# Newton's odd heads on the other half of the array, their inverse kept in both halves, and a bank pair for the two products

## The chip, the cores and the metric

The kernel runs as one program on the eight cores of one Trainium2 chip, each core with its own rows and no exchange between them. The metric is the device time in microseconds of the slowest core, as the median of repeated runs. The clock of TensorE (PE) has two levels in the records, 1.2 and 2.4 GHz; "granted clock" is the mean as a share of 2.4 GHz.

## The reference

One inference step of a one-layer encoder that mixes RWKV-7 (8 heads of 64) and latent attention, followed by an MLP. What matters here is the recurrence of a head,

```
S = S * w_t + sa * (kk_t * a_t) + v_t * k_t        # sa = S @ -kk_t, outer products
y_t = S @ r_t
```

which the kernel computes in chunks of 64 rows. A chunk needs the inverse of a 64x64 triangular matrix A for each of the 8 heads. All else of the reference (projection, token shift, layer norms, attention, MLP) is computed as well, and the change does not touch it.

## The kernel before

Three phases follow each other: the prefix (`phase_mix` with `late` false), the core's own and sample rows (`late` true), and the MLP. The prefix is the first 461 us of the profiled execution. It walks through units u = 0 to 8: unit 0 has the 16 meta rows, the others 128 rows (two chunks of 64, one in each half of the partitions). Every core walks through all of them, since the state of its own rows needs all earlier ones.

The order is written out by hand in `prefix_iteration(i)`: every engine goes through the same list of steps, each step meaning something else on each engine. In one iteration the grams, Newton's products, and the scan of unit i stand between the preparation of unit i+1 (`latent`, `shift`, `lora`, `decay`, `keys`, `products`, `turn_b`, `turn_kt`), the projection of unit i+2 (nine parts of 8 matmuls, L654) and the layer norm and transpose of unit i+3 (`ln`, `ln_out`, `turn_h`). In the last iteration, i = 7, the projection of own columns takes the place of the nine parts (L1171 splits its weights).

Names used below, all for one unit:

- gram: XC (two banks) and A (two banks), L627, 48 matmuls. DVE masks them into X0, CM and IA (L1279, four operations, XC first).
- T(v) and X(v), v = 0 to 4, written T0, X0, T1 ...: Newton's products, 16 matmuls of 64x64 each (L645, `both_chunks`). T is X times I+A; DVE makes F = 2I - T (L1282), written F0 to F4; X(v) is F times X, and ACT copies it to XA (L930), which T(v+1) reads. The trace has two records for each fp32 matmul, so a product is 32 records. Chunk 0 works on rows 0 to 63 and writes partitions 0 to 63, chunk 1 on the other half: two of the four 64x64 quarters of the array.
- through (L766): 16 matmuls into Z, whose odd heads are written to the other half, so that all four quarters are used.
- scan, for each chunk c: Z (L635), turn_b (khT and BT, L614) in chunk 0 and turn_kt (KT) in chunk 1, SA and S (L781, L785, L795). SA(c) and S(c) take two banks at the start of L781.
- the shift: SyncE moves rows to `prev` by DMA, then DVE (L1203, L1204, L1206) and GpSimd (L1397 to L1400) work on them.

PSUM results of all these but Z and the projection go through `Jobs`, a ring of banks: `J` has four banks in the prefix, `small`. `fill` of job q waits until job q-4 was taken (copied out) and returns bank q mod 4; `take` waits for the matmuls. Newton's products and A take part in that ring. The jobs of one unit in the ring's order are XC, XC, A, A, T0, X0, T1, cT, loraT, X1, T2, dec, aaa, X2, T3, inc, total, X3, T4, X4, khT, BT, SA0, S0, KT, SA1, S1.

Of the kernel before, what the change touches and what calls it, by code (L numbers as in the profile page):

```python
# [9 lines left out]
I32 = mybir.dt.int32  # L10
ALU = mybir.AluOpType
# [3 lines left out]
P = 128  # L15
# [363 lines left out]
def phase_mix(nc, io, K, kept, late):  # L379


    with ExitStack() as ctx:
# [57 lines left out]
        else:  # L440
# [13 lines left out]
            keep = sb("keep", [P, OWN + 1])  # L454
# [43 lines left out]
        small = [psum(f"R{i}", [P, 512]) for i in range(4)]  # L498
        J = Jobs(S, small[0:3] if late else small, "mid")
        O = small[3][:, :].rearrange("p (k n) -> p k n", k=PAIRS)  # L500
# [7 lines left out]
        block = ctx.enter_context(nc.Block())  # L508

# [14 lines left out]
        def wait_turned(eng, u, name):  # L524

            if u >= UP:
                J.wait_taken(eng, (u, name))

# [81 lines left out]
        def _(pe):  # L610
# [6 lines left out]
            def gram(u, name, n):  # L617
                m = min(n, CHUNK)
                banks = [J.fill(pe, (u, name, g)) for g in range(2)]
                ends = [None, None]  # L620
                for x_, (lhs, rhs) in enumerate(grams[name]):
                    for k in range(PAIRS):
                        for ck in range(chunks_of(u)):
                            C = rows_of(n, ck)
                            for g in range(2):
                                r, at = slice(HD * g, HD * g + HD), CHUNK * (PAIRS * x_ + k)
                                ends[g] = pe.matmul(banks[g][C, at:at + m], lhs[r, k, C], rhs[r, k, C], start=True, stop=True)  # L627
                for g in range(2):
                    J.filled(ends[g], (u, name, g))
# [9 lines left out]
            def both_chunks(u, name, v, n, lhs, rhs):  # L639
# [6 lines left out]
                J.filled(last)  # L646

# [10 lines left out]
            for s, u, v in steps:  # L658
# [81 lines left out]
                if s == "newton_t":  # L740
# [7 lines left out]
                if s == "newton_x":  # L748
                    J.wait_taken(pe, (u, "T", v))
                    both_chunks(u, "X", v, n, F, XA if v else X0)  # L750
# [19 lines left out]
                if s == "scan_z":  # L770
                    if v == 0:
                        J.wait_taken(pe, (u, "X", LEVELS[n] - 1))
# [156 lines left out]
        def _(act):  # L929
            copy = lambda out, in_, **more: act.activation(out, in_, ACT.Copy, **more)  # L930
            if not late:
# [3 lines left out]
            for s, u, v in steps:  # L935
# [93 lines left out]
                if s == "newton_x":  # L1029
# [101 lines left out]
        def _(dve):  # L1131
# [24 lines left out]
            for s, u, v in steps:  # L1156
# [111 lines left out]
                if s in ("grams", "grams_q"):  # L1268
                    for name, dst, mask in ((("XC", XC, up_c), ("A", IA, low_c)) if s == "grams" else (("QP", QP if late else None, eq_c),)):
                        for g in range(2):  # L1270
# [9 lines left out]
                if s == "newton_t":  # L1280
# [662 lines left out]
```

## Time and profile before

| | us |
|---|---|
| median of 3 runs | 872.81 (870.43 to 873.13) |
| profiled execution, its own time | 870.2 |
| span of its slowest core (core 1) | 868.4 |
| spans of the eight cores | 851.8 to 868.4 |
| PE busy | 745.4 (86%) |
| DVE busy | 489.8 (56%) |
| ACT busy | 286.8 (33%) |
| GpSimd busy | 154.0 (18%) |
| granted clock of core 1, mean | 0.868 |

All rows below are of core 1. A row of the timeline has the start (us from the span's start), the time it took, the engine, the line of the kernel, the operation with what it writes and reads, the shape, and the count; what stands in brackets is the idle time of the engine before it and what ended it. The end of a matmul is modelled, so that rows of PE overlap by a little.

### The profile page before, as it was taken

How to read it: one execution, taken by the hardware profiler on the slowest of the kernel's cores; microseconds unless marked ns; L12 is line 12 of the kernel's file. 1: busy time of each engine (PE TensorE's matmuls, PEld its weight loads, DVE VectorE, ACT ScalarE, POOL GpSimd, SP SyncE). 2: the span in 40 equal slices, each digit the busy share in tenths (PEclk: the TensorE clock that was granted, in tenths of full speed). 3: DMA queues.
4: the chain of work that ended last, by engine and by line, in shares of the span. 5: the costliest groups of instructions: out<-in, count | busy, mean ns of one | idle time of the engine just before them, and what ended most of it. 6: DMA issues, size and time to landing. Idle time of an engine off the chain costs nothing. (4 is left out here: it accounts for less than half of the span.)

```text
span 868.4 us, 19238 instructions; the slowest of 8 cores (851.8 to 868.4 us)
## 1 busy us (share of the span) xinstructions
PE 745.4 (86%) x8267; PEld 587.7 (68%) x8267; DVE 489.8 (56%) x906; ACT 286.8 (33%) x540; POOL 154.0 (18%) x148
## 2 busy tenths in 40 slices
PE   5697989999999999984997978997986749999993
PEld 2375776777777777773666555755644749999993
DVE  6666747676666666634533463343242476885656
ACT  4213313232323233232322213233143415764440
POOL 1222312030303201112100160111000003772000
PEclk9896989999999999995898965597787868998997
DMA  8511010101010102005104400000004953996830
GB/s 265 165 34 52 2 53 2 54 2 53 3 53 3 30 2 77 3 2 170 60 1 124 100 2 2 2 2 2 1 1 145 291 160 108 274 281 210 274 115 28
DMA packets 40765, 69.63 MB, mean 80 GB/s; under 512 B 4084, under 2 KB 30772, under 8 KB 40680
## 3 DMA queue, kind: packets, MB, share of 16 engines
q1 hardware_dynamic: 40020, 68.06, 25.8%
q8 instruction: 66, 1.08, 0.5%
q10 hardware_dynamic: 660, 0.34, 0.1%
q14 instruction: 19, 0.16, 0.1%
HBM read 62.03 MB, written 1.25 MB: 73 GB/s over the span
## 5 line engine op out<-in xcount | busy, mean ns | idle before, releaser
L645 PEld LDWEIGHTS e_R<-k_work 64*64 64x64 f32 (+1 forms) x2336 | 77.5, 138 | 37.4 <-issue 17.2
L645 PE MATMUL e_R<-k_work 64*64 64x64 f32 (+1 forms) x2336 | 87.7, 225 | 12.0 <-DVE k_work L1282 8.5
L1612 PE MATMUL c_b<-c_xT,c_w_hi 128*128 128x288 f32 x320 | 86.5, 363 | 7.8 <-DVE k_work L1770 5.5
L1613 PE MATMUL c_b<-c_xT,c_w_lo 128*128 128x144 f32 x320 | 76.8, 240 | 0.0
L1612 PEld LDWEIGHTS c_b<-c_xT,c_w_hi 128*128 128x128 f32 x320 | 65.8, 206 | 8.3 <-DVE c_w_lo L1743 5.8
L1612 PE MATMUL c_b<-c_hid,c_w_hi 128*128 128x288 f32 x256 | 65.7, 352 | 1.8 <-POOL c_hid L1813 1.8
L930 ACT ACTIVATE k_work<-e_R 128x512 f32<-128x512 f32 (+4 forms) x74 | 37.9, 537 | 88.1 <-PE e_R L645 81.6
L1613 PEld LDWEIGHTS c_b<-c_xT,c_w_lo 128*128 128x128 f32 x320 | 66.6, 208 | 0.0
L654 PE MATMUL e_wide<-e_wh,e_hT_hi 128*128 128x480 f32 (+1 forms) x216 | 58.7, 416 | 7.1 <-ACT e_wh L930 4.9
L1813 POOL TENSOR_TENSOR c_hid<-k_work,c_hid 128x144 fp32r<-128x144 f32 x32 | 45.3, 1433 | 99.9 <-ACT c_hid L1702 99.7
L1613 PE MATMUL c_b<-c_hid,c_w_lo 128*128 128x144 f32 x256 | 60.1, 235 | 0.0
L654 PE MATMUL e_wide<-e_wl,e_hT_hi 128*128 128x480 f32 (+1 forms) x216 | 55.0, 396 | 5.3 <-DVE e_wl L606 4.6
L654 PE MATMUL e_wide<-e_wh,e_hT_lo 128*128 128x480 f32 (+1 forms) x216 | 56.4, 405 | 0.0
L1743 DVE TENSOR_TENSOR c_w_lo<-k_work,c_w_hi 128x2048 fp32r<-128x2048 f32 x18 | 41.3, 2293 | 23.8 <-ACT c_w_hi L1694 23.8
L1282 DVE SCALAR_TENSOR_TENSOR k_work<-e_R,k_const 128x512 f32<-128x512 f32 (+1 forms) x38 | 24.9, 655 | 52.4 <-PE e_R L645 52.2
L654 PEld LDWEIGHTS e_wide<-e_wh,e_hT_hi 128*128 128x128 f32 (+1 forms) x216 | 39.6, 193 | 17.8 <-issue 5.1
L1612 PEld LDWEIGHTS c_b<-c_hid,c_w_hi 128*128 128x128 f32 x256 | 50.2, 196 | 2.0 <-issue 2.0
L1613 PEld LDWEIGHTS c_b<-c_hid,c_w_lo 128*128 128x128 f32 x256 | 51.0, 199 | 0.0
L654 PEld LDWEIGHTS e_wide<-e_wl,e_hT_hi 128*128 128x128 f32 (+1 forms) x216 | 37.7, 183 | 14.4 <-DVE e_wl L606 5.1
L654 PEld LDWEIGHTS e_wide<-e_wh,e_hT_lo 128*128 128x128 f32 (+1 forms) x216 | 39.5, 191 | 9.2 <-issue 1.4
L1694 ACT ACTIVATE c_w_hi<-k_work 128x2048 fp32r<-128x2048 f32 x18 | 34.4, 1911 | 17.7 <-PE c_b L1613 17.1
L1289 DVE COPY k_work<-e_R 64x256 f32<-64x256 f32 (+1 forms) x30 | 12.6, 421 | 35.3 <-PE e_R L785 35.1
(402 smaller groups left out, 1392.4 us busy)
## 6 DMA issues: line engine op xcount, KB each, us to landing
k_work<-w_up SPq DMA_DIRECT2D x8, 1024.0 KB, 7.4
k_work<-w_down SPq DMA_DIRECT2D x8, 1024.0 KB, 5.6
k_work<-w_all SPq DMA_DIRECT2D x5, 960.0 KB, 14.2
e_own_raw<-w_own SPq DMA_DIRECT2D x4, 1024.0 KB, 6.5
k_ln<-w_up SPq DMA_DIRECT2D x4, 1024.0 KB, 8.8
k_cT<-w_up SPq DMA_DIRECT2D x4, 1024.0 KB, 8.0
k_ln<-w_down SPq DMA_DIRECT2D x4, 1024.0 KB, 5.6
k_cT<-w_down SPq DMA_DIRECT2D x4, 1024.0 KB, 5.5
```

What stands on the lines that cost most here:

```text
L645: last = pe.matmul(bank[C, CHUNK * h:CHUNK * h + m], lhs[C, h, 0:m], rhs[C, h, 0:m], start=True, stop=True)
L654: last = pe.matmul(bank[0:rows, 0:cols.stop - cols.start], lhs[:, k, 0:rows], rhs[:, k, cols], start=a == 0 and k == 0, stop=a == 2 and k ...
L930: copy = lambda out, in_, **more: act.activation(out, in_, ACT.Copy, **more)
L1282: J.taken(dve.scalar_tensor_tensor(F[0:n, :, 0:m], heads(bank[0:n, :])[:, :, 0:m], -1.0, twice_c[0:n, 0:m].unsqueeze(1).to_broadcast([n, H ...
L1289: last = dve.tensor_copy(by_pair(SA[R, :])[:, g], by_pair(bank[out_rows(n, v, g), :])[:, g])
L1612: pe.matmul(bank[:, 0:2 * MINE], hi, x_.rearrange("p a n -> p (a n)"), start=first, stop=False, skip_group_check=True)
L1613: return pe.matmul(bank[:, 0:MINE], lo, x_[:, 0, :], start=False, stop=last, skip_group_check=True)
L1694: act.activation(shaped(w_hi[q % SPLIT], q), shaped(raw[q % RAW], q), ACT.Copy).then_inc(S("w_hi"), 1)
L1743: dve.tensor_tensor(shaped(w_lo[q % SPLIT], q), shaped(raw[q % RAW], q), shaped(w_hi[q % SPLIT], q).bitcast(F32), ALU.subtract).then_inc(S ...
L1813: pool.tensor_tensor(hid[:, f, 1, :], act_out[f % 3][:, :], hid[:, f, 0, :].bitcast(F32), ALU.subtract)\
```

## The change

Four things change, in the prefix alone (`late` false).

1. Newton's products use all four quarters (`pair_product`). T of an odd head is written to the other partition half, so F of that head lies in the half opposite to its X. X(v) needs F and X in the same half: ACT keeps a copy `XD` of the odd heads' X with the halves exchanged (`copy_odd`, two ACTIVATE of 64x256). It is made of X0 at the step `grams`, after XC was masked, and of XA after each X(v) but the last.
2. A, T and X have a bank pair of their own, `pair`, two banks wide: even heads in one bank, odd heads in the other, and two jobs that take turns in the two halves of each bank's columns (`NJ`).
3. The ring `J` has two banks in place of four. `fill` of job q waits until job q-2 was taken. Its jobs are now XC, XC, cT, loraT, dec, aaa, inc, total, khT, BT, SA0, S0, KT, SA1, S1.
4. X(v) waits on a new semaphore, `odd_copied`. For units of 128 rows the F operation of DVE stays one instruction of 128x512; A's mask is still two of 128x256.

```diff
-        small = [psum(f"R{i}", [P, 512]) for i in range(4)]
+        small = [psum(f"R{i}", [P, 512]) for i in range(4 if late else 2)]
         J = Jobs(S, small[0:3] if late else small, "mid")
...
+            both = psum("pair", [P, 1024])[:, :].rearrange("p (g x k d) -> p g x k d", g=2, x=2, k=PAIRS)
+            NJ = Jobs(S, [both[:, :, x_] for x_ in range(2)], "pair")
...
+            def pair_product(u, name, v, n, lhs, rhs):
+
+                m, pair = min(n, CHUNK), NJ.fill(pe, (u, name, v))
+                for k in range(PAIRS):
+                    for ck in range(chunks_of(u)):
+                        for g in range(2):
+                            C = out_rows(n, ck, g) if name == "X" else rows_of(n, ck)
+                            to = rows_of(n, ck) if name == "X" else out_rows(n, ck, g)
+                            other = rhs[C, 2 * k + g, 0:m] if name == "T" or g == 0 or n < P else XD[C, k, 0:m]
+                            h = PAIRS * g + k if name == "X" else 2 * k + g
+                            last = pe.matmul(pair[to, g, k, 0:m], lhs[C, h, 0:m], other, start=True, stop=True)
+                NJ.filled(last)
...
+                if s == "newton_x" and not late:
+                    NJ.wait_taken(pe, (u, "T", v))
+                    if n == P:
+                        wait_copied(pe, u, v)
+                    pair_product(u, "X", v, n, F, XA if v else X0)
...
+            def copy_odd(m):
+
+                for c_ in range(2):
+                    last = copy(XD[rows_of(P, c_ ^ 1), :, :], halves_of(m)[rows_of(P, c_), 1])
+                last.then_inc(S("odd_copied"), 1)
...
+                if s == "grams" and not late and n == P:
+                    for g in range(2):
+                        J.wait_taken(act, (u, "XC", g))
+                    copy_odd(X0)
+                if s == "newton_x" and not late:
+                    m, pair = min(n, CHUNK), NJ.take(act, (u, "X", v))
+                    NJ.taken(copy(halves_of(XA)[0:n, :, :, 0:m], pair[0:n, :, :, 0:m]), (u, "X", v))
+                    if n == P and v < LEVELS[n] - 1:
+                        NJ.wait_taken(act, (u, "X", v))
+                        copy_odd(XA)
```

How the order moves. First PE in the scan of unit 1. `e_R0` to `e_R3` are the banks of the ring and `e_mid_taken0` to `e_mid_taken3` the semaphores on which their copies out are counted; L614 is khT, then BT; L781 opens SA and S, and the second L614 is KT. Before:

```order
L614 MATMUL e_R2<-k_const,k_work 128x128 [waits e_mid_taken2,e_khT_src]
...
L614 MATMUL e_R3<-k_const,k_work 128x128 [waits e_mid_taken3,e_BT_src]
...
L781 MATMUL e_R1<-e_p1,k_work 64x64 [waits e_mid_taken1,e_mid_taken0]
...
L785 MATMUL e_R0<-k_work 64x64 [waits e_zr_ready]
...
L614 MATMUL e_R2<-k_const,k_work 128x128 [waits e_mid_taken2,e_KT_src]
...
L781 MATMUL e_R0<-e_p1,k_work 64x64 [waits e_mid_taken0,e_mid_taken3]
```

And now (L626 is the old L614, L827 the old L781, L831 the old L785):

```order
L626 MATMUL e_R0<-k_const,k_work 128x128 [waits e_mid_taken0,e_khT_src]
...
L626 MATMUL e_R1<-k_const,k_work 128x128 [waits e_mid_taken1,e_BT_src]
...
L827 MATMUL e_R1<-e_p1,k_work 64x64 [waits e_mid_taken1,e_mid_taken0]
...
L831 MATMUL e_R0<-k_work 64x64 [waits e_zr_ready]
...
L626 MATMUL e_R0<-k_const,k_work 128x128 [waits e_mid_taken0,e_KT_src]
...
L827 MATMUL e_R0<-e_p1,k_work 64x64 [waits e_mid_taken0,e_mid_taken1]
```

The order of the matmuls is the same, but the first L827 now waits for the copies of khT and BT, which stand directly before it, and the second for the copy of KT.

Second, ACT around the start of the iteration of unit 2, from the last operation of unit 1's scan on. L976 at the 128x256 row is the square for the next unit's `latent`. Before:

```order
L930 ACTIVATE k_work<-e_R 128x512 [waits e_mid_filled2]
L930 ACTIVATE e_hT_hi<-e_wide 128x512 [waits e_front_filled0]
L930 ACTIVATE e_hT_hi<-e_wide 128x512 [waits e_front_filled1]
L976 ACTIVATE k_work<-k_p 128x256 [waits e_front_taken1,e_kk_ready,e_front_taken0]
L930 ACTIVATE k_work<-e_R 128x512 [waits e_mid_filled2]
L930 ACTIVATE e_p<-e_wide,e_keep 128x480 [waits e_state_ready,e_front_filled0]
```

And now, where the copy helper is L976 and the square L1029:

```order
L976 ACTIVATE k_work<-e_R 128x512 [waits e_mid_filled0]
L976 ACTIVATE e_hT_hi<-e_wide 128x512 [waits e_front_filled0]
L976 ACTIVATE e_hT_hi<-e_wide 128x512 [waits e_front_filled1]
L976 ACTIVATE e_XD<-k_work 64x256 [waits e_mid_taken0,e_mid_taken1]
L976 ACTIVATE e_XD<-k_work 64x256
L1029 ACTIVATE k_work<-k_p 128x256 [waits e_front_taken1,e_kk_ready,e_front_taken0]
L976 ACTIVATE k_work<-e_pair 128x2x4x64 [waits e_pair_filled0]
L976 ACTIVATE e_XD<-k_work 64x256 [waits e_pair_taken0]
L976 ACTIVATE e_XD<-k_work 64x256
L976 ACTIVATE e_p<-e_wide,e_keep 128x480 [waits e_state_ready,e_front_filled0]
```

Two copies that wait for the masked XC now stand ahead of the square, and two more behind each copy of X.

## Rows read from the trace of the kernel before

**Rows 1.** Busy us by stretch: PE, PEld, DVE, ACT, POOL, PEclk, DMA, GB/s
```profile
210.50:254.80 44.30, 42.71 (x691) 33.73 (x690) 29.75 (x62) 14.01 (x29) 8.26 (x9) 1.00 0.09 28
```

**Rows 2.** Timeline of PE, the iteration of unit 3
```profile
210.51 1.63 PE L627 MATMUL e_R<-k_work 64*64 64x64 f32 x96
...
214.14 1.15 PE L645 MATMUL e_R<-k_work 64*64 64x64 f32 x32
...
217.13 1.15 PE L645 MATMUL e_R<-k_work 64*64 64x64 f32 x32
...
222.72 1.15 PE L645 MATMUL e_R<-k_work 64*64 64x64 f32 x32
...
225.86 1.15 PE L645 MATMUL e_R<-k_work 64*64 64x64 f32 x32
...
238.76 0.63 PE L766 MATMUL e_ZY<-k_p,k_work 64*64 64x64 f32 x30
240.01 1.15 PE L645 MATMUL e_R<-k_work 64*64 64x64 f32 x32 [0.62 <-DVE k_work L1282]
...
244.67 0.68 PE L781 MATMUL e_R<-k_p,k_work 64*64 64x64 f32 x16
...
251.41 0.68 PE L781 MATMUL e_R<-k_p,k_work 64*64 64x64 f32 x16
```

**Rows 3.** Timeline of DVE, the same iteration
```profile
211.93 2.00 DVE L1279 COPY_PREDICATED k_work<-k_const,e_R 128x512 f32<-128x512 int32 x4
213.82 0.14 DVE L1149 TENSOR_SCALAR k_work<-k_work 128x1 f32<-128x1 f32 x1
...
215.68 0.68 DVE L1282 SCALAR_TENSOR_TENSOR k_work<-e_R,k_const 128x512 f32<-128x512 f32 x1
217.56 0.82 DVE L1203 TENSOR_TENSOR k_work<-k_work,e_p 128x640 f32<-128x640 f32 x1 [1.20 <-DMA k_work<-scratch_carry]
...
221.96 0.68 DVE L1282 SCALAR_TENSOR_TENSOR k_work<-e_R,k_const 128x512 f32<-128x512 f32 x1
...
234.17 0.69 DVE L1242 TENSOR_TENSOR k_work<-e_R,k_work 128x512 f32<-128x512 f32 x1 [0.42 <-PE e_R L719]
...
239.27 0.69 DVE L1282 SCALAR_TENSOR_TENSOR k_work<-e_R,k_const 128x512 f32<-128x512 f32 x1
...
244.34 0.69 DVE L1257 COPY k_work<-e_R 128x512 f32<-128x512 f32 x1
```

**Rows 4.** Timeline of ACT, the same iteration
```profile
211.12 0.41 ACT L976 ACTIVATE k_work<-e_p 128x256 f32<-128x256 f32 x1
...
224.95 0.86 ACT L930 ACTIVATE k_work<-e_R 64x256 f32<-64x256 f32 x2
...
244.78 1.09 ACT L930 ACTIVATE k_work<-e_R 128x512 f32<-128x512 f32 x2 [0.24 <-PE e_R L614]
...
251.80 0.60 ACT L930 ACTIVATE k_work<-e_R 128x512 f32<-128x512 f32 x1
```

**Rows 5.** Groups by line in 60 to 440 us: busy, mean ns, idle before
```profile
L930 ACT ACTIVATE k_work<-e_ZY 64x256 f32<-64x256 f32 x24 | 9.1, 379 | 12.0 <-PE e_ZY L635 11.7
```

**Rows 6.** Timeline of PE, the scan of the meta unit
```profile
110.48 1.11 PE L781 MATMUL e_R<-k_p,k_work 16*64 16x64 f32 x16 [2.12 <-DVE k_work L1257]
...
113.34 3.57 PE L654 MATMUL e_wide<-e_wh,e_hT_lo 128*128 128x480 f32 x8
...
117.65 1.99 PE L654 MATMUL e_wide<-e_wl,e_hT_hi 128*128 128x480 f32 x8
```

**Rows 7.** Timeline of PE, X0 of unit 6
```profile
350.90 1.15 PE L645 MATMUL e_R<-k_work 64*64 64x64 f32 x32 [1.29 <-DVE k_work L1282]
```

**Rows 8.** Timeline of PE, end of unit 6's scan and the next gram
```profile
386.52 0.51 PE L795 MATMUL e_R<-k_work 64*64 64x64 f32 x10 [1.04 <-DVE k_work L1289]
...
387.07 2.79 PE L627 MATMUL e_R<-k_work 64*64 64x64 f32 x92
```

**Rows 9.** Timeline of PE, unit 7: the first L781 of its scan
```profile
440.98 0.68 PE L781 MATMUL e_R<-e_p,k_work 64*64 64x64 f32 x16
```

**Rows 10.** Timeline of DVE, unit 7: own columns' low half ahead of khT
```profile
441.13 2.29 DVE L1171 TENSOR_TENSOR e_own_lo<-e_own_raw,e_own_hi 128x2048 fp32r<-128x2048 f32 x1 [1.88 <-ACT e_own_hi L930]
```

More of the change, by code:

```diff
@@ L618, in gram @@
                 m = min(n, CHUNK)
-                banks = [J.fill(pe, (u, name, g)) for g in range(2)]
+                in_pair = name == "A" and not late
+                if in_pair:
+                    pair = NJ.fill(pe, (u, name))
+                    banks = [pair[:, g].rearrange("p k d -> p (k d)") for g in range(2)]
+                else:
+                    banks = [J.fill(pe, (u, name, g)) for g in range(2)]
                 ends = [None, None]
@@ L739, in _ @@
                     gram(u, "QP", n)
-                if s == "newton_t":
+                if s == "newton_t" and not late:
+                    if v:
+                        NJ.wait_taken(pe, (u, "X", v - 1))
+                    else:
+                        NJ.wait_taken(pe, (u, "A"))
+                        for g in range(2):
+                            J.wait_taken(pe, (u, "XC", g))
+                    pair_product(u, "T", v, n, XA if v else X0, IA)
+                if s == "newton_x" and not late:
[3 more added lines that the diff above has]
+                    pair_product(u, "X", v, n, F, XA if v else X0)
+                if s == "newton_t" and late:
                     if v:
@@ L1269, in _ @@
                     for name, dst, mask in ((("XC", XC, up_c), ("A", IA, low_c)) if s == "grams" else (("QP", QP if late else None, eq_c),)):
+                        if name == "A" and not late:
+                            pair = NJ.take(dve, (u, "A"))
+                            for g in range(2):
+                                over = mask.bitcast(I32)[0:n, 0:m].unsqueeze(1).to_broadcast([n, PAIRS, m])
+                                last = dve.copy_predicated(halves_of(dst)[0:n, g, :, 0:m], over, pair[0:n, g, :, 0:m])
+                            NJ.taken(last, (u, "A"))
+                            continue
                         for g in range(2):
@@ L1279, in _ @@
                             J.taken(dve.copy_predicated(to, over, src), (u, name, g))
-                if s == "newton_t":
+                if s == "newton_t" and not late:
+                    pair = NJ.take(dve, (u, "T", v))
+                    if n == P:
+                        last = dve.scalar_tensor_tensor(F[:, :, :], pair.rearrange("p g k d -> p g (k d)"), -1.0,
+                                                        twice_c.unsqueeze(1).to_broadcast([n, HEADS, m]), ALU.mult, ALU.add)
+                    else:
+                        for g in range(2):
+                            last = dve.scalar_tensor_tensor(F[0:n, PAIRS * g:PAIRS * (g + 1), 0:m], pair[0:n, g, :, 0:m], -1.0,
+                                                            twice_c[0:n, 0:m].unsqueeze(1).to_broadcast([n, PAIRS, m]), ALU.mult, ALU.add)
+                    NJ.taken(last, (u, "T", v))
+                if s == "newton_t" and late:
                     bank = J.take(dve, (u, "T", v))
```

20 lines of the change are left out of this document (15 added, 5 removed).

## The prediction

> **What bounds the kernel now.** I read the busy time by stretch, then the timelines of PE, DVE and ACT over one iteration, and at each place asked what ended the wait. The iteration of unit 3 takes 44.3 us, from a gram at 210.51 to the next at 254.79, and PE is busy for 42.7 of them at the full granted clock [rows 1]. So PE's time is the first thing to look at, and a shorter product looks like a gain. But PE's own waits are short only because its fill-in work just covers the others' latencies: at X4 it waits 0.62 us for F4 [rows 2]. The other engines have their own chains: DVE does the latent, then the shift once its DMA has landed, then F1, and F1 ends where X1 starts: 221.96 + 0.68 = 222.64 against 222.72 [rows 2, 3]. ACT ends XA1 at 224.95 + 0.86 = 225.81 and T2 starts at 225.86 [rows 2, 4]. Those two places are already bound by others; work taken from PE ahead of them gives nothing.
>
> **What a product gains.** A product on two quarters takes 1.15 us for 32 records. Work on four quarters is in the trace: the gram has 96 records in 1.63 us, 0.54 for 32, and `through` 30 in 0.63, 0.67 for 32 [rows 2]. `through` has just the halves and banks of the new T. So a product gains 0.48 to 0.61; I take 0.50, nearest to `through`. Seven units with ten products would give 35 us if nothing else waited.
>
> **The iteration of units 1 to 4 (four times), in unit 3's times.** All "earlier" is against the trace.
>
> Start: XC is masked at about 213.3 (the first two of four operations in 2.00 us from 211.93 [rows 3]; they are the larger ones, so about 1.4). ACT then makes the two copies of X0, 0.38 each by the nearest row [rows 5], and only after them the square, which had been at 211.12 [rows 4] and now ends at 213.35 + 0.77 + 0.5 = 214.65. DVE, ready at 213.82 [rows 3], waits 0.87 for it, F0 moves from 215.68 to 216.55 and ends at 217.23, and X0 starts at 217.3 instead of 217.13. What T0 gained is gone. F0 still ends before the shift's DMA lands (217.56 [rows 3]). I take that landing as fixed to the end of the transpose ahead of the gram, since SyncE issues it behind the load that waits for that transpose. So F1 and X1 stay at 221.96 and 222.72: the gains of T0, X0 and T1 are lost. X1's is lost at T2, since ACT's chain to XA1 hangs on DVE's work behind F1.
>
> Middle: T2, X2 and T3 run beside full fill-in work and give 3 x 0.50 = 1.5 us. DVE's operation on `inc` had waited 0.42 for PE (234.17), and from there DVE is busy without a gap to F4 at 239.27 [rows 3]. So F4 and X4 come 1.5 earlier; what X3 and T4 gain is waited away at X4. X4 itself adds 0.5: 2.0 earlier at turn_b.
>
> Scan: now the smaller ring. SA0 and S0 need khT's and BT's banks. BT's two copies end at 244.78 + 1.09 = 245.87, where L781 had started at 244.67 [rows 2, 4]: 1.25 with the 0.05 for the signal. khT's copy, 245.03 [rows 3], moves by only 1.5, to 243.5, and is not the last. So 2.0 - 1.25 = 0.75 is left. Then S1 needs KT's bank: KT's copy ends at 251.80 + 0.60 = 252.40 [rows 4] against L781 at 251.41 [rows 2], another 1.04. 0.75 - 1.04 = -0.29: the iteration ends 0.3 us **later**. The gram's second bank waits on S1 for 0.1, which falls beside X0's slack. Four iterations: 1.2 later. The copies behind X1 to X3 are hidden: ACT is busy 14.0 of 44.3 [rows 1] and each pair (0.77) is over before its X, since T and F take over 1.2.
>
> **Units 0, 5, 6, 7.** Unit 0 and the scan before it: no product gains (16 rows). KT now waits for khT's copy and S0 for KT's; the trace shows the same wait once, 2.12 at L781 behind DVE's khT copy [rows 6]. KT's transposes 0.6 and copy 0.5 now come behind it: 1.2, and 0.3 for the same at unit -1's end: 1.5 later. Unit 5: its shift lands early, no load ahead of it, so only X0 is bound (-0.1), then T1 to T3 count with X0: 2.8 at X4, 3.3 behind it, less 1.25 and 1.04: 1.0 earlier, 0.9 at the gram. Unit 6: X0 waited 1.29 for DVE [rows 7], where GpSimd's shift had run beside DVE's latent; it starts 1.1 earlier, and since this unit has no layer norm nearly all products count (nine to X4's end: 5.5), less 2.29: 3.2; less 0.5, as the gram follows S1 with no transpose between: 2.7 earlier. Unit 7 is bound by others up to X2: the square costs 0.87 again, and the shift hangs on the latent there: 1.8. ACT's copies ahead of the own columns' high half make X2 1.9, then X2 at half clock (0.9), T3, X3, T4 and X4: 4.8 earlier. There the ring bites most: L781 had started at 440.98 [rows 9], and DVE copies khT only behind the own columns' low half, which ends at 443.42 [rows 10]; with its 0.65 L781 would be at 444.07 - 4.8 = 439.3, and the own columns' projection follows 2.9 earlier instead of 4.8. Less KT's 1.0: 1.9 earlier at the phase's end.
>
> **Sum.** +1.5 + 1.2 - 1.9 = +0.8 us. The later phases are the same instructions.
>
> **The clock.** The new waits stand where PE has only small matmuls and transposes. Such a stretch had the clock fall twice: after the 2.12 of [rows 6], when a part of the projection took 3.57 instead of 1.99, and after the 1.04 of [rows 8], when the gram's 92 records took 2.79 instead of 1.63. A fall ahead of a projection part costs 1.6. Against it: after the 1.29 at X0 [rows 7] the product still took its 1.15. Six units get two such stretches each; I put one fall in, at 1.0 since a part of it falls into X0's slack. Forecast: 870.2 + 0.8 + 1.0 = 872.0 for the profiled execution, which stands 2.6 below its median; for the median 872.81 + 1.8 = **874.6**. Its own range, from 0.48 to 0.61 for a product and 0.3 us per iteration for what the copies take, is 870 to 878.
>
> **The rivals.** *Clock falls in most iterations.* For it: two new waits of over 1 us in each scan, next to transposes, and [rows 8], where one such wait was enough. Against: [rows 7], and the iterations of before, which run through the same scan at the full clock without these waits [rows 1]. Six falls at 1.6 on +0.8: 883; three: 878.4. It decides if the waits ahead of L781 come out as long as the one of [rows 8], 1.04, or longer. 37%.
>
> *The products do not get faster.* Two matmuls of different row halves still write one bank at once, at different partitions. Then nothing offsets the waits: 2.3 for each of six units, 3 in unit 7, some 1.7 from the squares and 1.5 at the start: 20 us, 893. Against it: `through`, with these halves and banks, at 0.63 [rows 2]. 5%. The Trainium skill states it as a rule: in "TensorEngine Tiling (Array Packing)", Restrictions and Gotchas, different row tiles cannot access the same PSUM bank at a time. By that rule `through` would take as long as a product, and the trace disagrees.
>
> *The gain comes through.* If the copies of BT and KT were no hindrance (ACT earlier, since its queue is mostly empty), units 1 to 4 would keep 2.0 each, and units 5 to 7 some 6 more: 859. Against: both chains hang on PE's own Z and transposes, and ACT's rows start within 0.1 of them. 4%. A milder form, 0.5 us less per iteration in waits: 869. 10%.
>
> The Trainium skill, in "TensorEngine Tiling (Array Packing)" under PSUM Bottleneck, says that tiling speeds up TensorE but not the copies out of PSUM, which may then become the bottleneck. Here that is T2, X4 and both L781; the trace agrees, with ACT's 1.09 for BT [rows 4] against 0.5 gained by a product.
>
> **How the numbers follow.** The forecast, within 0.3% of before (2.6 us, about what a measurement of this kernel can tell from no change): 44%. Slower: 37 + 5 = 42%. Faster: 14%. The range to leave out two in ten: down to 868 (the mild gain; the full one lies outside) and up to 885 (six falls and the small product's end; the 893 lies outside).
>
> **What would show it.** The products take 0.6 to 0.7 us for 32 records (right) or 1.15 (second rival). X1 stands 12.2 us behind its gram. L827 shows idle time ahead of it, 0.5 to 1.3 us each, put down to ACT's copies, twice in an iteration; the square follows the XD copies, and the latent waits 0.8 for it. Gram to gram is 44.3 to 44.7 in units 1 to 4. The forecast is wrong if these distances are under 43.5 (waits overrated), or if projection parts of 3.5 us turn up in several iterations (clock).

## The result: slower by 2.0%, and the profile after

The changed kernel takes 887.3 us (median of four runs, 885.0 to 889.4) against 871.6 of the kernel before on the same chip: a ratio of 1.020, interval 1.016 to 1.023. The forecast was 874.6 in a range of 868 to 885. The profiled execution took 889.4, with a span of 887.6 on core 1. In some executions of any of these kernels the cores of one die show a lower clock and take longer; the ratios leave such executions out and the medians do not, so that the ratios are the numbers to compare, and the profile of best2 in the table below is of a mild case of this kind.

The page of the changed kernel, its span and busy times:

```profile
span 887.6 us, 19309 instructions; the slowest of 8 cores (866.2 to 887.6 us)
PE 723.8 (82%) x8267; PEld 561.4 (63%) x8267; DVE 488.9 (55%) x909; ACT 317.7 (36%) x610; POOL 153.0 (17%) x148
```

PE was busy for 745.4 us before and is for 723.8 now; the span grew from 868.4 to 887.6 all the same. ACT has 31 us more, the copies. So the change did what it says. The question is where 22 us of PE's work went, and 19 more.

The distance from one gram to the next, as the median of the eight cores (us), with the start of the late phase and the number of stretches at 1.2 GHz that the trace lists per core in units 1 to 5. The kernels below `changed` are the experiments.

| kernel | unit 0 | units 1-4 | unit 5 | unit 6 | unit 7 | late phase starts | stretches |
|---|---|---|---|---|---|---|---|
| before | 40.3 | 177.1 | 44.2 | 43.8 | 73.6 | 459.8 | 0 |
| changed | 44.9 | 188.4 | 44.2 | 42.8 | 78.8 | 479.3 | 2 to 9 |
| two_quarters | 44.9 | 193.3 | 48.0 | 47.3 | 78.2 | 494.0 | 2 to 7 |
| sa_in_pair | 42.6 | 175.2 | 41.8 | 42.4 | 77.3 | 460.1 | 0 to 3 |
| filler | 44.8 | 180.7 | 43.8 | 42.9 | 78.0 | 471.5 | 0 to 1 |
| waits_before | 41.1 | 188.2 | 47.0 | 45.3 | 77.6 | 480.7 | 1 to 3 |
| sq_first | 45.2 | 184.9 | 43.7 | 43.0 | 77.4 | 476.3 | 3 to 8 |
| best | 41.8 | 174.7 | 41.7 | 41.6 | 76.5 | 459.0 | 1 to 4 |
| best2 | 38.1 | 174.2 | 41.2 | 41.2 | 75.5 | 451.5 | 1 to 3 |
| after_again | 44.6 | 189.2 | 44.5 | 43.8 | 77.5 | 479.8 | 3 to 9 |
| filler_all | 44.8 | 181.1 | 45.0 | 42.8 | 79.8 | 474.8 | 0 |
| best2_fill | 41.5 | 172.4 | 43.8 | 39.7 | 76.0 | 454.3 | 0 to 1 |
| best3 | 40.9 | 173.0 | 41.2 | 39.7 | 75.6 | 450.1 | 0 |
| best2_two | 39.6 | 178.8 | 44.4 | 45.0 | 77.3 | 466.3 | 0 |

All of the 19 us lie in the prefix: 4.6 in unit 0, 11.3 in units 1 to 4, 5.2 in unit 7, and unit 6 gives one back. Behind it the two kernels have the same instructions, and the cores differ among each other by more than the kernels do.

The busy time of the changed kernel by iteration on core 1, units 0 to 7; the granted clock stands ahead of the DMA share:

```profile
80.30:125.60 45.30, 40.14 (x338) 30.18 (x337) 24.75 (x59) 10.85 (x25) 7.74 (x7) 0.77 0.09 26
125.60:175.30 49.70, 42.90 (x689) 32.38 (x689) 29.99 (x62) 18.39 (x40) 8.80 (x12) 0.90 0.09 25
175.30:220.10 44.80, 38.44 (x692) 29.29 (x693) 29.73 (x62) 18.37 (x40) 7.70 (x9) 1.00 0.09 27
220.10:266.80 46.70, 40.38 (x692) 30.58 (x692) 30.06 (x62) 18.20 (x39) 8.28 (x9) 0.95 0.09 26
266.80:315.40 48.60, 42.30 (x690) 32.22 (x689) 29.50 (x62) 18.58 (x42) 7.94 (x10) 0.91 0.12 37
315.40:359.50 44.10, 38.32 (x688) 29.21 (x688) 28.32 (x63) 18.08 (x40) 6.58 (x10) 1.00 0.12 40
359.50:402.50 43.00, 37.13 (x680) 28.39 (x680) 22.78 (x49) 17.58 (x38) 6.70 (x9) 0.99 0.01 2
402.50:480.90 78.40, 52.35 (x704) 35.31 (x704) 31.92 (x52) 25.48 (x43) 7.85 (x6) 0.76 0.21 64
```

Two things are read here. In unit 2, at the full clock, PE is busy for 38.4 us where [rows 1] had 42.7, and the iteration is 44.8 long where that one was 44.3: 4.3 us of work are gone and nothing of them is time. And units 1, 3 and 4, with the clock at 0.90, 0.95 and 0.91, are 49.7, 46.7 and 48.6 long. The same instructions take 2 to 5 us more there.

The clean iteration, unit 2, on PE (timeline of the changed kernel, core 1; the first seven rows go from the gram to X1, the others from `through` to the second L827). What [rows 2] show of unit 3 before stands against it:

```profile
175.31 1.16 PE L644 MATMUL e_R<-k_work 64*64 64x64 f32 x64
...
178.79 0.69 PE L678 MATMUL e_pair<-k_work 64*64 64x64 f32 x32
...
182.13 0.27 PE L678 MATMUL e_pair<-k_work 64*64 64x64 f32 x1 [0.70 <-DVE k_work L1353]
...
184.67 0.69 PE L678 MATMUL e_pair<-k_work 64*64 64x64 f32 x32
...
187.27 0.30 PE L626 MATMUL e_R<-k_const,k_work 128*64 128x128 f32 x1 [1.20 <-ACT k_work L1043]
187.40 0.27 PE L626 MATMUL e_R<-k_const,k_p 128*64 128x128 f32 x1
187.61 0.27 PE L678 MATMUL e_pair<-k_work 64*64 64x64 f32 x1
...
200.90 0.65 PE L812 MATMUL e_ZY<-k_p,k_work 64*64 64x64 f32 x32
...
203.08 0.27 PE L678 MATMUL e_pair<-k_work 64*64 64x64 f32 x1 [1.53 <-DVE k_work L1353]
...
208.63 0.68 PE L827 MATMUL e_R<-k_p,k_work 64*64 64x64 f32 x16 [1.27 <-ACT k_work L976]
...
216.49 0.68 PE L827 MATMUL e_R<-k_p,k_work 64*64 64x64 f32 x16 [1.06 <-ACT k_work L976]
```

A product takes 0.69 us for its 32 records. What T0, X0 and T1 gain is waited away at X0 (0.70), and at L626 (1.20), the transposes for lora, which wait for lora's tanh on ACT; that hangs on the shift. X1 stands at gram + 12.3. What X3 and T4 gain, 0.9, goes at X4, which waited 0.62 for F4 in [rows 2] and waits 1.53 now. And both L827 wait for ACT's copies, 1.27 and 1.06. These places stood in the forecast, the last two with 1.25 and 1.04; only at the second it had X1 itself waiting for F1, where it is the transposes ahead of X1 that wait.

On ACT and DVE the new order at the start of the same iteration: the two copies XD, then the square (L1029), then the latent on DVE (L1212), which waited for it, and F0 (L1353):

```profile
178.00 0.85 ACT L976 ACTIVATE e_XD<-k_work 64x256 f32<-64x256 f32 x2 [2.17 <-DVE k_work L1349]
178.87 0.42 ACT L1029 ACTIVATE k_work<-k_p 128x256 f32<-128x256 f32 x1
...
179.51 0.15 DVE L1212 TENSOR_SCALAR k_work<-k_work 128x1 f32<-128x1 f32 x1 [0.95 <-ACT k_work L1029]
...
181.39 0.69 DVE L1353 SCALAR_TENSOR_TENSOR k_work<-e_pair,k_const 128x512 f32<-128x512 f32 x1
```

The difference between a clean and a long iteration is this (the changed kernel again, core 1, PE at the end of unit 3: behind the first L827, and ahead of the next gram):

```profile
254.50 3.02 PE L687 MATMUL e_wide<-e_wh,e_hT_lo 128*128 128x480 f32 x8
257.46 1.12 PE L841 MATMUL e_R<-k_work 64*64 64x64 f32 x16
...
262.80 0.68 PE L827 MATMUL e_R<-k_p,k_work 64*64 64x64 f32 x16 [1.06 <-ACT k_work L976]
...
265.71 1.11 PE L709 MATMUL e_wide<-k_const,k_h 128*128 128x128 f32 x4
```

A projection part takes 3.02 instead of 1.99, S 1.12 instead of 0.68, a transpose 1.11 instead of 0.66: the clock is at 1.2 GHz for a part of them. It fell just behind the first L827 with its wait, and once more behind the second.

This holds on all cores. Of the 40 stretches at 1.2 GHz that the eight cores have in units 1 to 5, 32 begin within 3 us behind one of the 80 waits at L827, and the other 8 just behind a wait of 1.5 to 2.5 us ahead of the transposes for lora. Behind the 40 waits at X4, of 1.5 us and so longer than those at L827, there is none. The length of a wait alone doesn't decide it.

### The profile page after: what moved, and what is told of

Same layout as the page of the kernel before. It is cut to its first block and busy times, and to the rows that moved or that the text cites. A ratio compares the mean times of both kernels' runs of the same rounds, so it can differ in the third digit from the quotient of the medians.

```text
span 887.6 us, 19309 instructions; the slowest of 8 cores (866.2 to 887.6 us)
## 1 busy us (share of the span) xinstructions
PE 723.8 (82%) x8267; PEld 561.4 (63%) x8267; DVE 488.9 (55%) x909; ACT 317.7 (36%) x610; POOL 153.0 (17%) x148
## 3 DMA queue, kind: packets, MB, share of 16 engines
HBM read 62.03 MB, written 1.25 MB: 71 GB/s over the span
## 5 line engine op out<-in xcount | busy, mean ns | idle before, releaser
L678 PEld LDWEIGHTS e_pair<-k_work 64*64 64x64 f32 (+1 forms) x1776 | 43.5, 137 | 49.0 <-DVE k_work L1353 25.4
L1692 PEld LDWEIGHTS c_b<-c_xT,c_w_hi 128*128 128x128 f32 x320 | 65.5, 205 | 13.6 <-DVE c_w_lo L1823 11.1
L678 PE MATMUL e_pair<-k_work 64*64 64x64 f32 (+1 forms) x1776 | 54.0, 227 | 23.2 <-DVE k_work L1353 18.7
L1692 PE MATMUL c_b<-c_hid,c_w_hi 128*128 128x288 f32 x256 | 62.6, 340 | 1.7 <-POOL c_hid L1893 1.7
L1893 POOL TENSOR_TENSOR c_hid<-k_work,c_hid 128x144 fp32r<-128x144 f32 x32 | 45.3, 1433 | 103.1 <-ACT c_hid L1782 102.9
L687 PE MATMUL e_wide<-e_wh,e_hT_lo 128*128 128x480 f32 (+1 forms) x216 | 62.9, 441 | 0.0
L687 PE MATMUL e_wide<-e_wl,e_hT_hi 128*128 128x480 f32 (+1 forms) x216 | 58.1, 414 | 4.0 <-DVE e_wl L618 4.0
L1823 DVE TENSOR_TENSOR c_w_lo<-k_work,c_w_hi 128x2048 fp32r<-128x2048 f32 x18 | 41.2, 2292 | 20.8 <-ACT c_w_hi L1774 20.8
L687 PEld LDWEIGHTS e_wide<-e_wh,e_hT_lo 128*128 128x128 f32 (+1 forms) x216 | 43.5, 209 | 11.0 <-issue 3.0
L1692 PEld LDWEIGHTS c_b<-c_hid,c_w_hi 128*128 128x128 f32 x256 | 48.1, 188 | 1.9 <-issue 1.9
L687 PEld LDWEIGHTS e_wide<-e_wl,e_hT_hi 128*128 128x128 f32 (+1 forms) x216 | 39.9, 193 | 13.6 <-DVE e_wl L618 4.6
L1353 DVE SCALAR_TENSOR_TENSOR k_work<-e_pair,k_const 128x512 f32<-128x512 f32 x35 | 24.1, 688 | 36.7 <-PE e_pair L678 36.5
L976 ACT ACTIVATE k_work<-e_pair 128x512 f32<-128x512 f32 (+1 forms) x38 | 21.6, 570 | 48.8 <-PE e_pair L678 48.4
```

What stands on the lines that cost most here:

```text
L678: last = pe.matmul(pair[to, g, k, 0:m], lhs[C, h, 0:m], other, start=True, stop=True)
L687: last = pe.matmul(bank[0:rows, 0:cols.stop - cols.start], lhs[:, k, 0:rows], rhs[:, k, cols], start=a == 0 and k == 0, stop=a == 2 and k ...
L1353: last = dve.scalar_tensor_tensor(F[:, :, :], pair.rearrange("p g k d -> p g (k d)"), -1.0, twice_c.unsqueeze(1).to_broadcast([n, HEADS, m ...
L1692: pe.matmul(bank[:, 0:2 * MINE], hi, x_.rearrange("p a n -> p (a n)"), start=first, stop=False, skip_group_check=True)
L1823: dve.tensor_tensor(shaped(w_lo[q % SPLIT], q), shaped(raw[q % RAW], q), shaped(w_hi[q % SPLIT], q).bitcast(F32), ALU.subtract).then_inc(S ...
L1893: pool.tensor_tensor(hid[:, f, 1, :], act_out[f % 3][:, :], hid[:, f, 0, :].bitcast(F32), ALU.subtract)\
```

## Experiments

**Theories.** A: the quarters do gain what their rows say; the waits at both L827 eat it, and the clock falls behind these waits, which takes most of the 11 us in units 1 to 4. B, in several forms: the XD copies cost the time, or the clock falls because shorter products leave PE less busy all over, or the falls are an accident without a price.

### The products on two quarters again

```diff
-                            C = out_rows(n, ck, g) if name == "X" else rows_of(n, ck)
-                            to = rows_of(n, ck) if name == "X" else out_rows(n, ck, g)
-                            other = rhs[C, 2 * k + g, 0:m] if name == "T" or g == 0 or n < P else XD[C, k, 0:m]
+                            C = to = rows_of(n, ck)
+                            other = rhs[C, 2 * k + g, 0:m]
```

(and no `copy_odd`, no wait for it)

> The changed kernel with one part undone: T and X are written by two quarters again, so there are no XD copies; pair and the ring of two stay. Theory A (the quarters do gain 0.46 us per product, and the ring's waits at L827 with the clock falls behind them cost more): without the quarters three products in each of units 1 to 4 count again (4 x 1.5), and those of units 5 to 7 (some 2.8 + 5 + 4), less 0.9 for a square no longer behind the XD copies in two units: 15 to 17 us slower than the changed kernel, 900 to 905; if a busier PE keeps its clock more often, down to 893. Theory B (the XD copies and their place ahead of the square are what costs): as fast as the changed kernel or faster, 880 to 888.

903.4 us, a ratio of 1.037 (1.031 to 1.042), within A's 900 to 905. Without the quarters, and without the copies that they need, the kernel is 16 us slower than the changed one: B in its first form is out. The product is back at 1.20 us, the wait ahead of L824 (the old L827) is the same, since it hangs on the ring alone (PE, core 1, unit 2):

```profile
175.58 1.20 PE L677 MATMUL e_pair<-k_work 64*64 64x64 f32 x32
...
207.23 0.68 PE L824 MATMUL e_R<-k_p,k_work 64*64 64x64 f32 x16 [1.27 <-ACT k_work L973]
...
215.09 0.68 PE L824 MATMUL e_R<-k_p,k_work 64*64 64x64 f32 x16 [1.06 <-ACT k_work L973]
```

It also has 2 to 7 stretches at 1.2 GHz per core, 41 in all, and each begins behind one of its 80 waits at L824. So they do not need short products; they come with the waits.

### The two waits alone, in the kernel before

```diff
+                if s == "scan_sa" and not late:
+                    if u or v == 0:
+                        wait_turned(pe, u + 1, "BT" if v == 0 else "KT")
```

> The kernel before with the two waits alone: the first L781 of an iteration also waits until BT was copied, the second until KT was; ring of four, products and copies unchanged. Theory A: 1.2 and 1.0 in seven units, 16 us, and clock falls behind them, some 1.6 for every second wait: 893 to 899, with stretches at 1.2 GHz between 117 and 387 us where the kernel before has none. Theory B: the waits alone, without falls: 887 to 889. If the waits are absorbed behind the scan: 875 to 880.

The ratio is 1.019 (1.015 to 1.024), 887.4 us: these two waits alone cost as much as the whole change, which has gains to set against them. Units 1 to 4 grow from 177.1 to 188.2. PE of unit 2 on core 4:

```profile
204.00 0.68 PE L784 MATMUL e_R<-k_p,k_work 64*64 64x64 f32 x16 [1.18 <-ACT k_work L933]
...
211.79 0.68 PE L784 MATMUL e_R<-k_p,k_work 64*64 64x64 f32 x16 [0.97 <-ACT k_work L933]
```

Four times 2.15 makes 8.6 of the 11.1. The rest goes with 1 to 3 stretches at 1.2 GHz per core, where the kernel before has none. By its time this is B's case, the waits without falls (887 to 889); the falls of A are there, but A had overrated their size (893 to 899). Behind these waits the clock falls less often, 14 times for 80 waits, than in the changed kernel, 32 times for 80. Why isn't settled. Long products are not the answer by themselves, since two_quarters has them too, with waits that are 0.1 longer and 2 to 7 stretches.

### The same waits, filled

Eight matmuls more ahead of each L827 in units 1 to 6, of 128x128 by 256 columns, into a part of the pair that is free there. Nobody reads them.

```diff
+                if s == "scan_sa" and not late and 0 < u < OWN - 1:
+                    for k in range(8):
+                        pe.matmul(NJ.bank((u, "T", LEVELS[n] - 1))[:, 0].rearrange("p k d -> p (k d)"), hT[0][:, k, :],
+                                  w_hi[0][:, k, 0:PAIRS * CHUNK], start=True, stop=True)
```

> The changed kernel with 8 matmuls of 128x128 by 256 columns more ahead of each L827 in units 1 to 6, into a part of the pair that is free there; their result is read by nobody. They fill the wait for the copies (about 1 us of 1.27 and 1.06). Theory A: the waits stay as long as they were for the scan, the clock does not fall behind them any more, and units 1 to 4 come back to 44.7 to 45 us each: 876 to 880. Theory B (falls have another cause, or the loss is in the waits alone): 887 to 890, with the falls where they were.

The profile says A. The idle time at both L827 is gone, the scan stands where it stood, and there are two stretches at 1.2 GHz left on eight cores where the changed kernel has forty. Units 1 to 4 take 180.7 for 188.4. PE of core 1 at the end of unit 3, and the row by stretch of that iteration (the granted clock is the 1.00):

```profile
253.12 0.66 PE L626 MATMUL e_R<-k_const,k_work 128*128 128x128 f32 x4
253.53 1.19 PE L825 MATMUL e_pair<-e_wh,e_hT_hi 128*128 128x256 f32 x8
254.83 0.68 PE L831 MATMUL e_R<-k_p,k_work 64*64 64x64 f32 x16
...
213.70:258.40 44.70, 40.28 (x704) 31.16 (x705) 29.65 (x62) 18.23 (x40) 8.29 (x9) 1.00 0.10 27
```

The time says little: 886.3 us, 1.018 (1.012 to 1.025). The late phase starts 7.8 us earlier on the median core, but the time is that of the slowest core, and in this execution core 0 took 212 us for the late phase, for which the median core takes 202. A's 876 to 880 was missed, and by the time alone A and B (887 to 890) can't be told apart. So it was done once more, with the changed kernel beside it on the same chip.

### Filled at three places, beside the changed kernel

The same filler, and eight more matmuls ahead of the transposes for lora; the changed kernel itself ran beside it on the same chip.

> The changed kernel once more, as the neighbour of the next one on the same chip: 885 to 889, units 1 to 4 together 186 to 190 on the median core, with 2 to 9 stretches at 1.2 GHz per core in units 1 to 5.

> The changed kernel with idle time of PE filled at three places of units 1 to 6: 8 matmuls of 128x128 by 256 columns (1.2 us) ahead of each L827, as before, and 8 more ahead of the transposes for lora (wait of 1.0 to 1.2 there); nobody reads their results. Theory A (the clock falls behind idle time next to small matmuls): no stretch at 1.2 GHz in units 1 to 5 on any core, units 1 to 4 together 180 to 181, the late phase starts 7 to 9 us ahead of the changed kernel's, and the time is 5 to 9 us under it in the same job, 878 to 882. Theory B (falls come at random or are paid elsewhere): stretches remain, or the time stays within 2 us of the changed kernel's.

The changed kernel: 891.5 us, ratio 1.022 (1.018 to 1.026), 2.5 above its 885 to 889. Filled: 884.0, ratio 1.014 (1.010 to 1.017). 7.6 us less, and the intervals do not meet. No stretch at 1.2 GHz in units 1 to 5 on any core, units 1 to 4 at 181.1 for 189.2. Adding work to PE makes the kernel faster: 8 us of what the change costs in these four units is the clock. A had a difference of 5 to 9 us, which came, and 878 to 882, which is missed by 2, as the changed kernel beside it was slower too. A's 7 to 9 at the start of the late phase came out as 5.0: the third filler has no cover in unit 5 (45.0 for 44.5), and unit 7 came out 2.3 longer, which stays unexplained.

### SA in the pair

Now the waits themselves are removed: SA(c) takes a job of the pair, so S(c) gets a bank that was left long ago.

```diff
-                    bank_sa, bank = J.fill(pe, (u, "SA", v)), J.fill(pe, (u, "S", v))
+                    SJ = J if late else NJ
+                    bank_sa, bank = SJ.fill(pe, (u, "SA", v)), J.fill(pe, (u, "S", v))
...
+                        to = (bank_sa[out_rows(n, v, h % 2), HD * h:HD * h + HD] if late
+                              else bank_sa[out_rows(n, v, h % 2), h % 2, h // 2, :])
```

> The changed kernel with SA(c) of the scan in the pair in place of the ring; S(c) then takes the bank that khT, or S(0), left long ago, so that neither L827 waits for BT's or KT's copy. Theory A: the waits of 1.27 and 1.06 go in seven units (16 us), and the clock falls that stood behind them go too, most of 19 us in the prefix: 864 to 868, and no stretch at 1.2 GHz between 130 and 350 us. Theory B (the clock falls because shorter products leave PE less busy over the whole iteration): the waits go, falls stay in most units and even grow: 872 to 878.

The ratio to the kernel before is 0.999 (0.996 to 1.003), so 2% less than the changed kernel. The median of the runs that the ratio counts is 869.5 us (873.8 of all). PE of core 2 at the end of unit 3: the second L828 (the old L827) waits for nothing, the first 0.75 for khT's copy on DVE.

```profile
244.27 0.68 PE L828 MATMUL e_R<-k_p,k_work 64*64 64x64 f32 x16 [0.75 <-DVE k_work L1323]
...
251.02 0.68 PE L828 MATMUL e_R<-k_p,k_work 64*64 64x64 f32 x16
```

The late phase starts 19.2 us earlier than in the changed kernel, as A had it. The time is 2 above A's 864 to 868. A had spread the gain over seven units, but unit 7 keeps 77.3 (73.6 before) and unit 0 42.6. A had no stretch at 1.2 GHz left between 130 and 350 us, and in units 1 to 5 there are up to three per core, nine in all; but none of them begins in the scan, where the waits went: all nine begin behind the wait for lora.

### The square ahead of the copies

In ACT's order `copy_odd(X0)` moves behind the square.

```diff
-                if s == "grams" and not late and n == P:
+                if s == "newton_t" and v == 0 and not late and n == P:
```

> The changed kernel with ACT's two copies of X0 behind the square for the latent, not ahead of it; all else as changed. Theory C (the shift's landing is fixed to the load in units 1 to 5, and hangs on the latent only in unit 7): units 1 to 5 unchanged within 0.3 us each, unit 7 2 us shorter from its gram to the late phase, unit 6 up to 1: 884 to 885. Rival D (the 0.9 us that the latent loses counts in every unit): 5 to 6 us less, 881 to 882.

> Both at once: SA(c) in the pair and the copies of X0 behind the square. Theory C: on the 460.1 us at which the late phase starts with SA in the pair alone, 2 less in unit 7 and up to 1 in unit 6: 457 to 458, and 3 less than the 873.8 of that kernel: 870 to 871, a ratio of 0.996 to the kernel before. Rival D: 6 to 7 less, 867.

Alone it is not to be told from the changed kernel: 888.0 us, ratio 1.019 (1.014 to 1.024), outside both forecasts; units 1 to 4 vary with the clock by more than what is asked. On top of SA in the pair it gives 0.996 (0.994 to 0.999) with 868.6 us. Unit 7 is 0.8 shorter and unit 6 0.8, units 1 to 4 by 0.5 together. The late phase starts 1.1 earlier, where C had 2 to 3, and the time is 0.9 below the 869.5 of SA in the pair alone, where C had 3 less and D 6 to 7. The units speak for C, with less than half of its 2 us in unit 7: in units 1 to 5, where D had 0.9 each, 0.6 are gained in all, as another wait ends last there, the shift.

### khT in the pair as well

> The last kernel with khT's transposes in the pair too, so that KT's transposes no longer wait for khT's copy where the ring's first bank is khT's (in unit 0 and ahead of it 2.55 us, of which the kernel before waited 2.12 at L781 for the same copy). Unit 0 1.0 to 2 us shorter, the rest unchanged: 1.5 us less than the last kernel. If the wait only moves to SA(0), which now waits for khT's copy itself, unit 0 keeps its length: the same as the last kernel.

863.1 us, ratio 0.988 (0.983 to 0.993): faster than both kernels, and 5.5 less than the last one where 1.5 was expected. Unit 0 goes from 41.8 to 38.1, again more than was expected. In the changed kernel the small ring had put this wait into unit 0 (PE, core 1; the second projection row is at the lower clock, and so is an earlier one):

```profile
98.31 3.48 PE L687 MATMUL e_wide<-e_wh,e_hT_lo 128*128 128x480 f32 x8
...
113.01 1.09 PE L626 MATMUL e_R<-k_const,k_work 128*128 128x128 f32 x4 [2.55 <-DVE k_work L1320]
114.87 1.12 PE L827 MATMUL e_R<-k_p,k_work 16*64 16x64 f32 x16 [0.78 <-ACT k_work L976]
...
117.73 3.57 PE L687 MATMUL e_wide<-e_wh,e_hT_lo 128*128 128x480 f32 x8
```

and in the fastest one it is in two short pieces, with the projection at its full speed (PE, core 1, the same place, then unit 3):

```profile
108.60 1.09 PE L626 MATMUL e_R<-k_const,k_work 128*128 128x128 f32 x8
110.52 0.68 PE L837 MATMUL e_R<-k_p,k_work 16*64 16x64 f32 x16 [0.83 <-ACT k_work L990]
111.81 1.05 PE L845 MATMUL e_pair<-k_work 16*16 16x64 f32 x16 [0.61 <-DVE k_work L1338]
112.79 1.99 PE L687 MATMUL e_wide<-e_wh,e_hT_lo 128*128 128x480 f32 x8
...
215.66 0.30 PE L626 MATMUL e_R<-k_const,k_work 128*64 128x128 f32 x1 [2.01 <-ACT k_work L1057]
```

So the wait is shorter, and behind it the clock was kept on this core (3.57 becomes 1.99). The last row shows where the gain of T0, X0 and T1 lies now: 2.01 us of idle time for lora. Three products are free there, and no fewer instructions on PE can change it. It is also where the clock still falls: all 16 stretches of this kernel in units 1 to 5 begin behind that wait.

### Filling that wait too

> The fastest kernel so far (SA and khT in the pair, square first) with 12 matmuls of 128x128 by 256 columns (1.8 us) in the wait of 2.0 us ahead of the transposes for lora, units 1 to 6. Theory A: the 1 to 3 stretches at 1.2 GHz that are left in its units 1 to 5 stood behind that wait and go, 1.6 us each: the late phase starts 2 to 4 us earlier, 859 to 861. Theory B: they stay, and the filler adds up to 0.3 in each unit: 863 to 865.

> The kernel with SA and khT in the pair, the square first and the 12 extra matmuls ahead of the transposes for lora, now in the iterations of units 1 to 4 alone, where the 2.0 us wait is. In the last run the same filler stood also in the iterations of units 0 and 5, where there is no such wait, and they were 3.4 and 2.6 us longer. Theory A (those were the filler's own 1.7 us, without cover): units 0 and 5 back to 38 to 40 and 41.2, units 1 to 4 stay at 172 to 173 together without stretches at 1.2 GHz: 859 to 862. Rival (the fall only moves to where PE next waits, unit 0's end or unit 5): units 0 and 5 stay at 41 and 43.8, 866.

With the filler in units 0 to 5: 866.2 us, ratio 0.994 (0.991 to 0.996), no gain, and above both forecasts. Units 1 to 4 went down by 1.8, and the stretches at 1.2 GHz nearly all went, but units 0 and 5 grew by 3.4 and 2.6. With the filler in units 1 to 4 alone: 862.1 us, ratio 0.989 (0.985 to 0.994). Unit 5 is back at 41.2, so there it was the filler's own time. Unit 0 stayed at 40.9 without a filler in it; it differs between cores by 3 to 6 us in every kernel, and whether its 38.1 in one profile is the rule isn't settled. Against the fastest kernel without filler (0.988) nothing is gained that these runs can tell: only one to three falls per core were left to win, and X4 with its own wait of 1.5 us stands behind them, which can take up a part of what they cost.

### What the quarters are worth once the banks are right

The fastest kernel with the products on two quarters and without XD.

> The fastest kernel so far with the products on two quarters and without the copies XD; pair, SA and khT in it, and the ring of two stay. It tells what the quarters are worth once no bank is waited for. By the 0.46 us per product: X0, T0 and T1 are bound by the shift in units 1 to 5, so seven products count in each of units 1 to 4 only as far as no one else waits, 1.7 us each as the rows of the fastest kernel show against the kernel before, and 3 in units 5, 6 and 7: 15 us, 878. If the gain of the fastest kernel came from the banks and not from the quarters: 865 to 870.

Ratio 1.006 (1.003 to 1.009), against 0.988 with the quarters: 1.8%, 16 us, as the forecast of 15 had it. Its parts came out otherwise: 4.6 in units 1 to 4 where 7 was put, 3.2, 3.8 and 1.8 in units 5, 6 and 7 for 3 each, and 1.5 in unit 0, where no product gains and nothing was put. The pair and the ring of two without the quarters are 5 us slower than the ring of four.

## Why the forecast was wrong

On the median core the late phase starts 19.5 us later, where 1.8 was forecast. Of these 17.7 us units 1 to 4 hold 9.1, unit 7 4.4, unit 0 3.1 and units 5 and 6 1.7 (medians, which do not add up exactly).

**The products** gained what [rows 2] said: 0.69 for 1.15 to 1.20, 0.46 to 0.5 each. The rival that they don't is out. The Trainium skill says in "TensorEngine Tiling (Array Packing)", Restrictions and Gotchas, that different row tiles can't access one PSUM bank at a time; by that a product would have stayed at 1.15. The trace disagrees for this layout, in which the row halves write different partitions of the bank.

**Units 1 to 4, the waits**: right place by place and nearly in size. Forecast 44.3 + 0.3, measured 44.8 in the clean iteration of core 1. On the median core the four units with the waits filled take 180.7, 3.6 more than before where 1.2 was forecast; how much of the other 2.4 is the filler's own time isn't known. X1 at gram + 12.2 was forecast, 12.3 measured; the latent waits 0.95 (0.87), L827 1.27 and 1.06 (1.25 and 1.04).

**The clock**: this is the step that failed. One fall was put in, at 1.0 us. Filled waits gave back 7.7 us in units 1 to 4 in one pair of profiles and 8.1 in the other, so this term was too small by some 7 us, more than half of the 12.7 between forecast and time. The rival named its own condition (waits ahead of L781 of 1.04 or longer), and the forecast's own sum had them at 1.25 and 1.04: by its own numbers the condition was met, and the rival should have been the forecast. [rows 7] was put against it, a wait of 1.29 behind which the clock held. But a fall is not certain behind any single wait. Unit 2 of core 1 has both waits and keeps the clock, units 1, 3 and 4 have the same waits and lose it. With 12 such waits per core the number to forecast was a share, and one wait that passed says little of a share. Of the three cases that the prediction showed, [rows 6] to [rows 8], all of core 1, two fell. The other cores of the same trace would have given shares, and other ones: within 3 us behind the 2.12 of [rows 6] the clock falls on seven cores of eight, behind the wait of [rows 8] on core 1 alone, and behind that of [rows 7], 1.07 to 1.33 long, on none. The 32 of 80 at L827 lie between, so the share depends on the place as well as on the length, and what in the place decides it stays open.

**Unit 0**: forecast 1.5 later, measured 4.6. The waits were sized nearly right: from the first transposes to L827 it is 5.67 us on core 1, where it had been 3.81 to L781, so 1.9. Most of the rest on this core is again the clock, as in the projection part ahead of it with its 3.48, which stands ahead of the new waits and isn't explained by them. The two distances begin at these rows (PE, core 1; first the kernel before, then the changed one) and end at the L781 of [rows 6] and the L827 at 114.87 shown above:

```profile
106.67 1.70 PE L614 MATMUL e_R<-k_const,k_work 128*128 128x128 f32 x12 [0.45 <-DVE k_work L1252]
```

```profile
109.20 1.26 PE L626 MATMUL e_R<-k_const,k_work 128*128 128x128 f32 x8 [0.44 <-DVE k_work L1315]
```

**Units 5 and 6**: forecast 0.9 earlier, then 2.7 in sum, so 1.8 in unit 6 itself; measured 0 and 1.0. In unit 5 the products' 3.3 is nearly right: with SA in the pair, where one wait of 0.75 is left, it is 2.4 shorter than before. In unit 6 it is 1.4 then, less than was put. Of the rest in the changed kernel, 0.9 in unit 5 and 0.8 in unit 6, a part is seen on core 1 in unit 5: X4 comes 2.2 earlier, not 2.8, since it waits 1.52 for F4 there as in units 1 to 4. What took the others stays open.

**Unit 7**: forecast 2.7 earlier at its gram and 1.9 at the phase's end, so 0.8 longer itself; measured 5.2 longer on the median core and 3.5 on core 1. There the rows are (PE of core 1; first the changed kernel, whose gram is at 402.5, then three rows of the kernel before, whose gram is at 386.8):

```profile
434.62 3.78 PE L687 MATMUL e_wide<-e_own_hi,e_hT_hi 128*128 128x512 f32 x8
...
442.56 0.69 PE L678 MATMUL e_pair<-k_work 64*64 64x64 f32 x32
...
459.00 0.68 PE L827 MATMUL e_R<-e_p,k_work 64*64 64x64 f32 x16 [3.16 <-DVE k_work L1320]
...
460.13 3.60 PE L687 MATMUL e_wide<-e_own_hi,e_hT_hi 128*128 128x512 f32 x8
...
475.73 0.68 PE L827 MATMUL e_R<-e_p,k_work 64*64 64x64 f32 x16 [1.00 <-ACT k_work L976]
```

```profile
419.56 2.81 PE L654 MATMUL e_wide<-e_own_hi,e_hT_hi 128*128 128x512 f32 x8
...
425.94 1.15 PE L645 MATMUL e_R<-k_work 64*64 64x64 f32 x32
...
443.48 2.11 PE L654 MATMUL e_wide<-e_own_hi,e_hT_hi 128*128 128x512 f32 x8 [0.99 <-DVE e_own_lo L1171]
```

The first projection of own columns takes 7.9 us to the next product instead of 6.4: the low clock of this unit reaches further into it. I had moved every row by its products and left the clock in these rows as it was, and so Z comes 1.0 earlier behind the gram than before and not the 2.1 of the forecast. The wait for khT's copy came as forecast, but behind it a projection part takes 3.60 instead of 2.11, the same fall as in the other units, 1.5. That makes 2.6 on core 1, nearly the whole of 3.5 against 0.8. The median core has 1.7 more, which these rows don't show. The 1.0 for KT came as forecast.

**The range** ended at 885 and left out 887.3. It held six falls; the measured kernel has five per core on average and up to nine in units 1 to 5 alone, and more time lost in units 0 and 7.

## What to carry to other kernels

A shorter instruction on the busiest engine is worth only what no wait takes back. Look at each place where that engine already waits and count how many of the shortened instructions lie ahead of it; here six of ten never counted. When buffers are traded for speed, the question is which job gets the bank of the job directly before it: two such pairs cost as much as the change brought, and moving two jobs to the other pair of banks, with the square ahead of ACT's copies, turned 2.0% slower into 1.2% faster. And where an engine has two clocks, price each new wait with its fall as a share times its cost, not as an accident: here 0.4 of the waits at L827, at about 1.5 us (7.7 us for the five stretches of a core), and count the shares over all cores of the trace.

## What the runs showed of the hardware

The clock of TensorE falls from 2.4 to 1.2 GHz behind waits that are short: in the changed kernel 32 times behind the 80 waits of 1.0 to 1.3 us at L827, with small matmuls and transposes around them. It does so in one iteration and not in the next with the same instructions and the same waits. Behind the 40 waits of 1.5 us at X4 in the same kernel, which stand between `through` and a projection part, it never did. Work whose result nobody reads, 1.2 us of it in each wait at L827 and ahead of the transposes for lora, kept the clock at 1.00 in units 1 to 5 on all eight cores and took 0.85% off the time. In all kernels here with an empty wait of over a microsecond in each scan the trace lists stretches at 1.2 GHz in units 1 to 5; in the kernel before, best2_two and the filled ones it lists none or nearly none. The Trainium skill, in "TensorE: Matmul & The Clock Gate", section "A second HAM failure mode: psum-queue depth-cycling", tells of a kernel that goes through PSUM banks so that TensorE has small idle times between its groups, and whose clock swings between the two levels. The trace agrees, with 49.7, 46.7 and 48.6 us against 44.8 for an iteration.
